# The second feed-forward of a fused three-layer block with seven half-token products in place of four for each two by two weight tiles

## The chip, the core and the metric

The kernel runs as one launch on one core of a Trainium2 chip. The core has a matrix engine (TensorE, PE in the profile, with its weight loads as PEld), VectorE (DVE), ScalarE (ACT), GpSimd (POOL) and SyncE (SP), which issues most DMA transfers. Data lies in SBUF, 128 partitions wide; matmuls write to eight PSUM banks of 128 x 512 float32, and GpSimd doesn't read those. Engines run on their own and meet at semaphores. The metric is the device time of one execution in microseconds; before the change it was 1668.25 us, the median of 3 runs (1667.75 to 1669.43).

## What is computed

A batch of 256 tokens of width 1024 goes through an LRU layer and an attention layer, each with modulation from a conditioning vector and a feed-forward of hidden width 2816, then through a third layer of three mixers (a recurrence, a pooling, an attention) and 16 experts. All data are float32. The part that is changed is the feed-forward of the second layer (layer 1):

```python
D_FF = -(-8 * D_MODEL // (3 * 256)) * 256          # 2816

def swiglu(h, w_gate, w_up, w_down):
    return (jax.nn.silu(h @ w_gate) * (h @ w_up)) @ w_down
...
    h = modulate(rmsnorm(x, norm_ffn[l]), sh_f, sc_f)
    x = x + g_f[:, None, :] * swiglu(h, ffn_w_gate[l], ffn_w_up[l], ffn_w_down[l])
```

## The kernel before

Activations are held transposed: `xT` (the residual) and `hT` (the normed input) are 8 tiles of 128 features by 256 tokens, `hid` is 22 such tiles. A weight matrix is cut into 128x128 tiles; one matmul has a weight tile as its stationary operand and 256 tokens as its moving one, and sums over the tiles k of a column in one PSUM bank.

Weights come from DRAM in the order in which they are used, packed in chunks of 16 tiles (1 MB). SyncE loads the chunks into a ring of 6 slots, in order (`sync_program`); `Feed.tile` hands the next tile to PE and, at a chunk's first tile, lets PE wait for the slot's semaphore `filled`. A slot is loaded again when the engine that owned its last chunk has passed `freed` (PE) or `freed_v` (VectorE). Some chunks are VectorE's: the modulation vectors are multiplied there, with 128x1024 multiply-adds straight from the ring (`mod_vectors`), two a step, and PE then sums the partial results over the partitions with 8 one-column matmuls (`add_partitions`). One of these vectors, the last, runs beside the second feed-forward: four steps and the sum, placed by the argument `fill`. Each expert chunk goes to one of 22 slots, the 16 beside the ring being parts of the arena and of tensors that are free by then.

`ffn` (in `tensor_program`, `scalar_program` and `vector_program`) runs over the 22 hidden columns f: 8 matmuls for gate and 8 for up into banks 2(f%2) and 2(f%2)+1. ScalarE takes a tanh of the gate's bank, VectorE two multiply-adds (line 1774) that leave `hid[f]`; PE waits for `ffn_hid` of two columns before. Column 0 uses inputs that are scaled but not yet normed, so that PE needn't wait for the norm (`scaled_column`). Then `residual` runs over the 8 output columns with 22 matmuls each, and VectorE adds each bank to `xT`; ScalarE squares it for the next norm. GpSimd has no part in it; its next work, some memsets, waits for the end of this feed-forward (`s.res`).

The attention stands before, the input projection of the third layer behind it. A helper records each operation, so most instructions carry one line: 506 matmul, 1354 activation, 1768 tensor-tensor, 1774 scalar-tensor-tensor, 2488 GpSimd's tensor-tensor.

## Time and profile before

| | |
|---|---|
| median of 3 runs | 1668.25 us |
| span of the profiled execution | 1663.0 us |
| PE busy | 1475.3 us (89%) |
| PEld busy (beside PE) | 1125.7 us (68%) |
| DVE busy | 584.2 us (35%) |
| ACT busy | 273.8 us (16%) |
| POOL busy | 69.4 us (4%) |
| DMA, mean over the span | 244 GB/s |

The profile is of one execution, whose span is 1663.0 us; the median of the runs is 5.25 us longer than that span. A busy share is an average over stages with different limits, so the slices and windows tell more than the table: each digit of a slice is a tenth of it. A matmul's recorded duration holds its way through the array and overlaps the next one's; the distance from one start to the next, or a window's length over the count in it, is what it takes in a row. A float32 product shows as two passes, each with a weight load.

### The profile page before, as it was taken

How to read it: one execution, taken by the hardware profiler on the slowest of the kernel's cores; microseconds unless marked ns; L12 is line 12 of the kernel's file. 1: busy time of each engine (PE TensorE's matmuls, PEld its weight loads, DVE VectorE, ACT ScalarE, POOL GpSimd, SP SyncE). 2: the span in 40 equal slices, each digit the busy share in tenths (PEclk: the TensorE clock that was granted, in tenths of full speed). 3: DMA queues.
4: the chain of work that ended last, by engine and by line, in shares of the span. 5: the costliest groups of instructions: out<-in, count | busy, mean ns of one | idle time of the engine just before them, and what ended most of it. 6: DMA issues, size and time to landing. Idle time of an engine off the chain costs nothing.

```text
span 1663.0 us, 25562 instructions
## 1 busy us (share of the span) xinstructions
PE 1475.3 (89%) x11176; PEld 1125.7 (68%) x11176; DVE 584.2 (35%) x1242; ACT 273.8 (16%) x655; POOL 69.4 (4%) x101
## 2 busy tenths in 40 slices
PE   6999999999999999999988899999997667666664
PEld 4888888888788888888776777887853223223221
DVE  3976544345245111136747632324221000000001
ACT  3152100001231000002333432221200000000001
POOL 0041000000000000000111113000000000000000
PEclk8999999999999999999999999999998777878777
DMA  9946878876335444444100002334999999999996
GB/s 386 351 150 232 326 278 306 324 300 257 127 108 222 177 152 152 152 152 149 55 27 27 27 27 76 127 108 174 395 364 420 420 420 419 420 420 420 419 420 278
DMA packets 57775, 405.94 MB, mean 244 GB/s; under 512 B 6200, under 2 KB 8504, under 8 KB 9152
## 3 DMA queue, kind: packets, MB, share of 16 engines
q1 hardware_dynamic: 52832, 381.97, 58.4%
q10 hardware_dynamic: 4832, 22.33, 3.4%
q8 instruction: 89, 1.46, 0.4%
q14 instruction: 22, 0.18, 0.0%
HBM read 403.21 MB, written 1.06 MB: 243 GB/s over the span
## 4 chain that ended last, share of the span: by engine, by line
PE 63%; DMA 24%; DVE 9%; ACT 2%; issue 1%; POOL 1%; SPq 0%; DVEq 0%; POOLq 0%
PE bank L506 62%; DMA arena<-weights 11%; DMA weight_ring<-weights 10%; DVE arena L1768 3%; DVE arena L1774 3%; DMA residual_T<-weights 2%; ACT arena L1354 1%; DVE arena L1932 1%; PE bank L513 1%; DVE arena L1771 1%; POOL arena L2488 1%; DVE ies_modulation_rows_rstd L2241 0%; DMA arena<-x 0%; ACT L1354 0%; DVE arena L2179 0%
## 5 line engine op out<-in xcount | busy, mean ns | idle before, releaser
L506 PE MATMUL bank<-normed_T,weight_ring 128*128 128x256 f32 x2528 | 574.8, 383 | 5.2 <-ACT arena L1354 2.4
L506 PEld LDWEIGHTS bank<-normed_T,weight_ring 128*128 128x128 f32 x2528 | 473.4, 190 | 75.6 <-ACT arena L1354 5.5
L506 PE MATMUL bank<-arena 64*64 64x64 f32 (+6 forms) x4438 | 316.9, 309 | 74.5 <-DMA arena<-weights 54.9
L506 PE MATMUL bank<-arena,weight_ring 128*128 128x256 f32 (+1 forms) x1568 | 348.1, 380 | 1.1 <-DVE arena L1774 0.6
L506 PEld LDWEIGHTS bank<-arena 64*64 64x64 f32 (+4 forms) x4438 | 216.0, 140 | 173.6 <-DMA arena<-weights 69.6
L506 PEld LDWEIGHTS bank<-arena,weight_ring 128*128 128x128 f32 x1568 | 295.3, 190 | 41.8 <-DVE arena L1774 1.0
L1354 ACT ACTIVATE arena<-bank 128x256 f32<-128x256 f32 (+3 forms) x288 | 109.3, 382 | 1013.2 <-PE bank L506 673.5
L1774 DVE SCALAR_TENSOR_TENSOR arena<-arena,bank 128x256 f32<-128x256 f32 x105 | 44.2, 421 | 221.1 <-PE bank L506 130.3
L1774 DVE SCALAR_TENSOR_TENSOR ies_modulation_rows_rstd<-ies_modulation_rows_rstd,bank 128x256 f32<-128x256 f32 x32 | 13.5, 421 | 277.7 <-ACT ies_modulation_rows_rstd L1354 154.6
L1774 DVE SCALAR_TENSOR_TENSOR arena<-weight_ring,silu_c,arena 128x1024 f32<-128x1024 f32 x77 | 98.9, 1284 | 2.4 <-DVE arena L1774 0.4
L506 PE MATMUL bank<-weight_ring,arena 128*32 128x256 f32 (+1 forms) x576 | 56.5, 454 | 26.0 <-DMA weight_ring<-weights 25.9
L506 PE MATMUL bank<-arena,ies_modulation_rows_rstd 128*32 128x256 f32 x640 | 53.6, 480 | 22.4 <-DMA arena<-weights 17.4
L2488 POOL TENSOR_TENSOR arena<-arena 128x256 f32<-128x256 f32 (+5 forms) x71 | 57.1, 814 | 301.9 <-ACT arena L1354 164.2
L506 PEld LDWEIGHTS bank<-weight_ring,arena 128*32 128x32 f32 (+1 forms) x576 | 22.6, 125 | 55.7 <-DMA weight_ring<-weights 33.9
L1774 DVE SCALAR_TENSOR_TENSOR residual_T<-bank,modulation,residual_T 128x256 f32<-128x256 f32 x32 | 15.5, 484 | 126.6 <-PE bank L506 126.5
L1354 ACT ACTIVATE arena<-arena 128x256 f32<-128x256 f32 (+4 forms) x115 | 51.2, 478 | 41.9 <-POOL arena L2488 14.4
L506 PEld LDWEIGHTS bank<-arena,ies_modulation_rows_rstd 128*32 128x32 f32 x640 | 21.3, 131 | 52.3 <-DMA arena<-weights 29.4
L506 PE MATMUL bank<-weight_ring,ies_modulation_rows_rstd 128*32 128x256 f32 (+1 forms) x416 | 41.3, 537 | 12.8 <-DMA weight_ring<-weights 10.5
L1354 ACT ACTIVATE normed_T<-residual_T 128x256 f32<-128x256 f32 x40 | 16.2, 415 | 206.4 <-DVE residual_T L1774 203.2
L1768 DVE TENSOR_TENSOR arena<-arena 128x256 f32<-128x256 f32 (+3 forms) x99 | 47.1, 489 | 7.0 <-ACT arena L1354 3.9
L2458 DVE COPY ies_modulation_rows_rstd<-bank 128x256 f32<-128x256 f32 x16 | 6.8, 425 | 116.6 <-PE bank L506 116.6
L1768 DVE TENSOR_TENSOR arena<-arena,bank 128x512 f32<-128x512 f32 (+1 forms) x44 | 28.9, 661 | 48.8 <-PE bank L506 48.5
(152 smaller groups left out, 707.5 us busy)
## 6 DMA issues: line engine op xcount, KB each, us to landing
weight_ring<-weights SPq DMA_DIRECT2D x238, 1024.0 KB, 6.3
arena<-weights SPq DMA_DIRECT2D x110, 1024.0 KB, 27.4
arena<-weights ACTq DMA_DIRECT2D x14, 1024.0 KB, 22.2
normed_T<-weights SPq DMA_DIRECT2D x7, 1024.0 KB, 27.5
residual_T<-weights SPq DMA_DIRECT2D x7, 1024.0 KB, 27.8
arena<-packed ACTq DMA_DIRECT2D x1, 2721.5 KB
arena<-bias_by_distance ACTq DMA_DIRECT2D x2, 1024.0 KB, 18.5
arena<-x SPq DMA_DIRECT2D x1, 1024.0 KB, 5.0
```

The source lines that it names most:

```text
L506: return e.matmul(out, lhsT, rhs, start=start, stop=stop, skip_group_check=True)
L513: return e.transpose(out, in_, ident[0:n, 0:n])
L1354: return e.activation(out, in_, f, **kw)
L1768: return e.tensor_tensor(out, a, b, op)
L1771: return e.tensor_scalar(out, a, s1, s2, op0, op1) if s2 is not None else e.tensor_scalar(out, a, s1, None, op0)
L1774: return e.scalar_tensor_tensor(out=out, in0=a, scalar=sc, in1=b, op0=op0, op1=op1)
L1932: e.reciprocal(m.rg[:, o], m.rg[:, o]).then_inc(s.gate_sig, 1)
L2458: e.tensor_copy(m.ye, B[3][:, 0:QW]).then_inc(s.e_y, 1)
L2488: return e.tensor_tensor(out, a, b, op)
```

## The change

For two by two weight tiles W (rows k and k+1, columns n and n+1) and the two halves of the tokens, `ffn` forms eight half products: four tiles by two halves. The new `ffn_of_sevens` forms seven, of sums and differences on both sides, and joins them into the same four outputs (Winograd's form of Strassen's scheme):

- The tokens' sides: four sums for each block of two tiles, on VectorE (`half_sums`), for `hT` once, for `hid` as each pair of its columns is done.
- The weights' sides: four differences for each block, on GpSimd, straight from the ring into two buffers `w_sums`, one subtraction of 128x1024 and two of 128x512 for a chunk of four blocks. Three of the seven products use weights as they are, four use differences.
- The products: 128 columns each, into four plus three quarters of two banks. PE first does the three plain products of a chunk's four blocks, then waits for GpSimd's `seven_w`, then does the other four.
- The outputs: ScalarE copies the first product out of its bank (`first_product`), VectorE joins the rest with four additions (`join`).

Three pairs of banks go round. Of gate and up the first two columns stay as they were (`PLAIN`), the other 20 go in 10 pairs; each pair is two groups (gate, up) of four blocks, one chunk each. Of down the first six columns go in three pairs of 11 blocks, the last two stay. The chunks must begin at a block, so the stream is padded twice by 8 tiles, before this feed-forward and before `w_branch_attn_2`: one chunk more in all. GpSimd's wait for the end of the stage comes behind its subtractions.

On PE the second column onwards of the feed-forward before, 16 products for each hidden column:

```order
L506 MATMUL bank<-arena,weight_ring 128x257 x14
L506 MATMUL bank<-normed_T,weight_ring 128x256 x128
L506 MATMUL bank<-packed_consts,arena 128x1 x8
L506 MATMUL bank<-normed_T,weight_ring 128x256 x208
L506 MATMUL bank<-arena,weight_ring 128x256 x177
```

and in the changed kernel, with the first chunk of the first pair (`arena` as the weight is GpSimd's buffer, as the moving side VectorE's sums):

```order
L597 MATMUL bank<-arena,weight_ring 128x257 x14
L597 MATMUL bank<-normed_T,weight_ring 128x256 x16
L597 MATMUL bank<-normed_T,weight_ring 128x128 x2
L597 MATMUL bank<-arena,weight_ring 128x128
L597 MATMUL bank<-normed_T,weight_ring 128x128 x2
L597 MATMUL bank<-arena,weight_ring 128x128
L597 MATMUL bank<-normed_T,weight_ring 128x128 x2
L597 MATMUL bank<-arena,weight_ring 128x128
L597 MATMUL bank<-normed_T,weight_ring 128x128 x2
L597 MATMUL bank<-arena,weight_ring 128x128
L597 MATMUL bank<-arena 128x128 x3
L597 MATMUL bank<-normed_T,arena 128x128
```

The products of 256 columns give way to twelve plain products of 128 and then sixteen with differences, of which the first four are shown.

On DVE one pair of the changed kernel, the second, between two of the vector's steps (`gate_exp` is the semaphore of ScalarE's copy, `gelu` that of a join, `filled2` a ring slot):

```order
L1983 TENSOR_TENSOR arena<-bank,arena 128x2x128 [waits v_link,gate_exp,seven_sum]
L1983 TENSOR_TENSOR arena<-bank,arena 128x256 [waits v_link] x2
L1983 TENSOR_TENSOR arena<-bank,arena 128x128
L1989 SCALAR_TENSOR_TENSOR arena<-arena 128x512 [waits seven_sum,ffn_tanh,gelu,v_link]
L1983 TENSOR_TENSOR arena<-bank,arena 128x2x128 [waits gate_exp]
L1983 TENSOR_TENSOR arena<-bank,arena 128x256 [waits v_link] x2
L1983 TENSOR_TENSOR arena<-bank,arena 128x128
L1989 SCALAR_TENSOR_TENSOR arena<-arena 128x512 [waits gelu,v_link]
L1983 TENSOR_TENSOR arena<-arena 128x128 [waits v_link]
L1983 TENSOR_TENSOR arena<-arena 128x128
L1983 TENSOR_TENSOR arena<-arena 128x128 [waits v_link] x2
L1989 SCALAR_TENSOR_TENSOR arena<-weight_ring,silu_c,arena 128x1024 [waits v_link,filled2]
```

Before, the same two hidden columns were four multiply-adds of 128x256 with a bank as one input.

On POOL, behind the LRU's last products, where the memsets stood before:

```order
L2793 TENSOR_TENSOR arena<-arena 128x256 [waits g_link]
L2793 TENSOR_TENSOR arena<-weight_ring 128x1024 [waits filled3]
L2793 TENSOR_TENSOR arena<-weight_ring,arena 128x512 [waits g_link] x2
L2793 TENSOR_TENSOR arena<-weight_ring 128x1024 [waits filled4]
L2793 TENSOR_TENSOR arena<-weight_ring,arena 128x512 [waits g_link] x2
L2793 TENSOR_TENSOR arena<-weight_ring 128x1024 [waits seven_sum,filled0]
L2793 TENSOR_TENSOR arena<-weight_ring,arena 128x512 [waits g_link] x2
```

The first two chunks' differences wait for their weights alone, from the third on for the products of the chunk two before as well.

The core of the diff:

```diff
+SEVEN = (1,)
+BLOCKS = 4
+PLAIN = 2
+PAIRS = (KF - PLAIN) // 2
+SEVEN_COLS = 6
+DOWN_BLOCKS = KF // 2
+GROUP_BANKS = ((5, 4), (0, 1), (2, 3))
+N_GROUPS = len(GROUP_BANKS)
+P1, P2, P6 = 0, P, 2 * P
+P7, P5, P4, P3 = 0, P, 2 * P, 3 * P
...
+    def sevens_tiles(self, name, blocks, columns):
+        self.tile(name, 2 * blocks[0], columns[0])
+        self.n -= 1
+        self.chunks[self.mine].pop()
+        nb, j = len(blocks), self.n % TPC
+        assert j + 4 * nb <= TPC
+        for dk, dn in ((0, 0), (0, 1), (1, 1), (1, 0)):
+            self.chunks[self.mine] += [(name, 2 * b + dk, columns[i] + dn) for i, b in enumerate(blocks)]
+        self.n += 4 * nb
+        slot, fill, _ = PLACES[self.mine]
+        return self.m.slots[slot][:, j * P:(j + 4 * nb) * P], slot, fill
...
+    def pad(self):
+        left = -self.n % TPC
+        self.chunks[self.mine] += self.chunks[self.mine][-1:] * left
+        self.n += left
+        self.over += left > 0
...
+    def seven_products(name, blocks, columns, part, sums, banks, first, last, before_block=lambda b: None):
+        w, slot, fill = feed.sevens_tiles(name, blocks, columns)
+        nb = len(blocks)
+        feed.sevens.append((w, slot, fill, nb))
+        q = len(feed.sevens)
+        raw, t = tiles(w, P), tiles(m.w_sums[(q - 1) % 2], P)
+        runs = [list(g) for _, g in itertools.groupby(range(nb), lambda i: columns[i])]
+        for run in runs:
+            for i in run:
+                b = blocks[i]
+                before_block(b)
+                one, two = B[banks(columns[i])[0]], B[banks(columns[i])[1]]
+                s_ = tiles(sums[b], P)
+                feed.sevens_begun(mm(one[:, P1:P1 + P], raw[:, i, :], part(2 * b, 0), first(b), last(b)))
+                mm(one[:, P2:P2 + P], raw[:, 3 * nb + i, :], part(2 * b + 1, 0), False, last(b))
+                mm(two[:, P3:P3 + P], raw[:, 2 * nb + i, :], s_[:, 3, :], first(b), last(b))
+            if run is runs[0]:
+                e.wait_ge(s.seven_w, WEIGHTS0 + q)
+            for i in run:
+                b = blocks[i]
+                one, two = B[banks(columns[i])[0]], B[banks(columns[i])[1]]
+                s_ = tiles(sums[b], P)
+                mm(two[:, P5:P5 + P], t[:, i, :], s_[:, 0, :], False, last(b))
+                mm(two[:, P7:P7 + P], t[:, nb + i, :], s_[:, 2, :], False, last(b))
+                mm(one[:, P6:P6 + P], t[:, 2 * nb + i, :], s_[:, 1, :], False, last(b))
+                ins = mm(two[:, P4:P4 + P], t[:, 3 * nb + i, :], part(2 * b + 1, 1), False, last(b))
+            ins.then_inc(s.seven_sum, 1)
+        feed.sevens_done()
+    def ffn_of_sevens(layer, norm_in, h_at, norm_out, fill):
...
+        at = SEVEN.index(layer)
+        groups = JOINED0 + at * (2 * PAIRS + SEVEN_COLS // 2)
+        for p in range(PAIRS):
+            for half, name in enumerate(("gate", "up")):
+                g = 2 * p + half
+                if g == 0:
+                    e.wait_ge(s.seven_h, HALVES0 + at + 1)
+                if g >= N_GROUPS:
+                    e.wait_ge(s.joined, groups + g - N_GROUPS + 1)
+                elif g:
+                    e.wait_ge(s.ffn_hid, hid_before(layer) + g)
+                seven_products(f"ffn_{name}{layer}", range(KD // 2), [PLAIN + 2 * p] * (KD // 2), lambda k, t: hT[:, k, t * P:(t + 1) * P],
+                               m.h_sums, lambda n: GROUP_BANKS[g % N_GROUPS], lambda b: b == 0, lambda b: b == KD // 2 - 1)
...
+            fill(p)
+        todo = [(b, n) for n in range(0, SEVEN_COLS, 2) for b in range(DOWN_BLOCKS)]
+        pair = [None]
+        def banks(n):
+            return GROUP_BANKS[(2 * PAIRS + n // 2) % N_GROUPS]
+        def before_block(b):
+            if b == 0:
+                pair[0] = 0 if pair[0] is None else pair[0] + 1
+                e.wait_ge(s.joined, groups + 2 * PAIRS - N_GROUPS + 1 + pair[0])
+            if pair[0] == 0:
+                e.wait_ge(s.seven_hid, HIDDEN0 + at * DOWN_BLOCKS + b + 1)
+        for i in range(0, len(todo), BLOCKS):
+            some = todo[i:i + BLOCKS]
+            seven_products(f"ffn_down{layer}", [b for b, _ in some], [n for _, n in some], lambda k, t: m.hid[:, k, t * P:(t + 1) * P],
+                           m.hid_sums, banks, lambda b: b == 0, lambda b: b == DOWN_BLOCKS - 1, before_block)
+        for n in range(SEVEN_COLS, KD):
+            if n == SEVEN_COLS:
+                e.wait_ge(s.joined, groups + 2 * PAIRS + 1)
...
-    ffn(1, NORM_FFN1, 4 * KD, NORM_FINAL, lambda f: steps(last, f < PER_VECTOR or f == KD), lambda n: None)
+    feed.pad()
+    ffn_of_sevens(1, NORM_FFN1, 4 * KD, NORM_FINAL, lambda p: steps(last, p <= PER_VECTOR))
...
+        def first_product(g, segment, bank):
+            e.wait_ge(s.seven_sum, segment)
+            if g:
+                e.wait_ge(s.joined, JOINED0 + g)
+            act(m.p1, B[bank][:, P1:P1 + P], ACT.Copy).then_inc(s.seven_p1, 1)
+        n_before = at * (2 * PAIRS + DOWN_SEGMENTS)
+        for g in range(2 * PAIRS):
+            first_product(groups + g, n_before + g + 1, GROUP_BANKS[g % N_GROUPS][0])
+            if g % 2 == 0:
+                if g == 0:
+                    e.wait_ge(s.ffn_hid, tanhs + PLAIN)
+                else:
+                    e.wait_ge(s.seven_hid, HIDDEN0 + at * DOWN_BLOCKS + g // 2 + 1)
+                e.wait_ge(s.joined, JOINED0 + groups + g + 1)
+                act(m.sig_, m.joined[0], ACT.Tanh, scale=0.5).then_inc(s.ffn_tanh, 1)
...
+    def half_sums(out, x, sem):
+        link(tt(out[0], x(1, 0), x(1, 1), ALU.add))
+        link(tt(out[2], x(0, 0), x(1, 0), ALU.subtract))
+        link.wait()
+        link(tt(out[1], out[0], x(0, 0), ALU.subtract))
+        link.wait()
+        tt(out[3], x(0, 1), out[1], ALU.subtract).then_inc(sem, 1)
+    def join(banks, half):
+        g = next(groups_done)
+        one, two = B[banks[0]], B[banks[1]]
+        out, step = m.joined[half], (8 - 4 * half) * P
+        at = m.joined_at + half * 4 * P
+        ends = tiles(m.area[:, at:at + 2 * step], step)[:, :, 0:P]
+        e.wait_ge(s.seven_p1, FIRST0 + g)
+        link(tt(ends, tiles(one[:, P2:P6 + P], P), m.p1.unsqueeze(1).to_broadcast([P, 2, P]), ALU.add))
+        link.wait()
+        link(tt(tiles(m.u34, P), tiles(two[:, P7:P5 + P], P), m.u2.unsqueeze(1).to_broadcast([P, 2, P]), ALU.add))
+        link.wait()
+        link(tt(out[:, P:3 * P], two[:, P4:P3 + P], m.u34, ALU.add))
+        tt(out[:, 3 * P:4 * P], two[:, P5:P5 + P], m.u34[:, 0:P], ALU.add).then_inc(s.joined, 1)
+        link.wait()
+        e.wait_ge(s.joined, JOINED0 + g)
+        return out
...
+        def hidden_sums(b):
+            half_sums([m.hid_sums[b][:, i * P:(i + 1) * P] for i in range(4)], lambda t, j: m.hid[:, 2 * b + j, t * P:(t + 1) * P], s.seven_hid)
+        e.wait_ge(s.ffn_hid, hids + PLAIN)
+        hidden_sums(0)
+        for p in range(PAIRS):
+            f = PLAIN + 2 * p
+            for half in range(2):
+                g = 2 * p + half
+                e.wait_ge(s.seven_sum, before + g + 1)
+                if half:
+                    e.wait_ge(s.ffn_tanh, hids + PLAIN + p + 1)
+                    link(stt(m.sig_, m.sig_, 1.0, m.joined[0], ALU.add, ALU.mult))
+                join(GROUP_BANKS[g % N_GROUPS], half)
+            link(stt(m.hid[:, f:f + 2, :], tiles(m.sig_, T), 0.5, tiles(m.joined[1], T), ALU.mult, ALU.mult))
+            link.wait()
+            hidden_sums(p + 1)
+            fill(p)
+        next_norm()
+        def joined(n):
+            if n >= SEVEN_COLS:
+                return None
+            if n % 2 == 0:
+                stop = before + 2 * PAIRS + PAIR_ENDS[n // 2]
+                e.wait_ge(s.seven_sum, stop)
+                join(GROUP_BANKS[(2 * PAIRS + n // 2) % N_GROUPS], 0)
+            return m.joined[0][:, n % 2 * T:(n % 2 + 1) * T]
+        residual(m.mods(layer, 5), norm_out, joined=joined)
...
+        for c in range(n_chunks):
+            q = at * n_chunks + c
+            w, slot, fill, nb = sevens[q]
+            n, t = nb * P, m.w_sums[q % 2]
+            e.wait_ge(s.filled[slot], 16 * fill)
+            if c >= 2:
+                e.wait_ge(s.seven_sum, ends[c - 2])
+            link(tt(t[:, 0:2 * n], w[:, n:3 * n], w[:, 0:2 * n], ALU.subtract))
+            link.wait()
+            link(tt(t[:, 2 * n:3 * n], w[:, 2 * n:3 * n], t[:, 0:n], ALU.subtract))
+            link.wait()
+            tt(t[:, 3 * n:4 * n], w[:, 3 * n:4 * n], t[:, 2 * n:3 * n], ALU.subtract).then_inc(s.seven_w, 1)
+    e.wait_ge(s.res, res_before(4))
```

## Rows read from the trace of the kernel before

**Rows 1.** The page: engines' busy time, and PE, clock, DMA and GB/s in 40 slices.

```profile
PE 1475.3 (89%) x11176; PEld 1125.7 (68%) x11176; DVE 584.2 (35%) x1242; ACT 273.8 (16%) x655; POOL 69.4 (4%) x101
...
PE   6999999999999999999988899999997667666664
...
DMA  9946878876335444444100002334999999999996
GB/s 386 351 150 232 326 278 306 324 300 257 127 108 222 177 152 152 152 152 149 55 27 27 27 27 76 127 108 174 395 364 420 420 420 419 420 420 420 419 420 278
```

**Rows 2.** The chain of waits in order of time: start us, us, what.

```profile
481.71 281.38 PE bank L506 x1314
...
1152.16 47.08 PE bank L506 x240
...
1248.52 27.61 DMA residual_T<-weights
```

**Rows 3.** Windows, feed-forward: us, PE, PEld, DVE, ACT, POOL busy (x), granted clock, DMA share, GB/s.

```profile
507.20:521.30 14.10, 14.10 (x67) 12.27 (x66) 10.01 (x21) 6.20 (x13) 0.00 (x0) 1.00 0.38 132
521.30:661.20 139.90, 139.90 (x657) 123.37 (x657) 24.90 (x50) 7.68 (x20) 0.00 (x0) 1.00 0.50 181
661.20:737.20 76.00, 76.00 (x353) 66.91 (x353) 11.95 (x30) 4.20 (x8) 0.00 (x0) 1.00 0.43 152
```

**Rows 4.** Groups by form within 521.3 to 661.2, on PE, PEld and ACT.

```profile
L506 PE MATMUL bank<-normed_T,weight_ring 128*128 128x256 f32 x640 | 138.5, 379 | 0.0
...
L506 PEld LDWEIGHTS bank<-normed_T,weight_ring 128*128 128x128 f32 x639 | 121.3, 190 | 16.5
...
L1354 ACT ACTIVATE arena<-bank 128x256 f32<-128x256 f32 x20 | 7.7, 384 | 132.2 <-PE bank L506 132.2
```

**Rows 5.** Timeline of PE from 569: start us, us, what.

```profile
569.46 1.84 PE L506 MATMUL bank<-packed_consts,arena 128*128 128x1 f32 x16
```

**Rows 6.** Windows where the DMA-bound stretch begins (columns as in rows 3).

```profile
1200.00:1216.00 16.00, 14.80 (x121) 11.71 (x124) 7.65 (x29) 6.15 (x14) 0.65 (x2) 1.00 0.68 264
1216.00:1250.00 34.00, 30.78 (x498) 17.78 (x494) 5.21 (x16) 2.38 (x7) 0.00 (x0) 1.00 1.01 409
1250.00:1650.00 400.00, 265.80 (x2946) 111.98 (x2937) 29.89 (x81) 13.13 (x33) 0.00 (x0) 0.79 1.00 416
```

**Rows 7.** Window over the experts' first gather (columns as in rows 3).

```profile
1210.86:1214.44 3.58, 3.57 (x32) 3.58 (x32) 1.05 (x5) 0.60 (x1) 0.00 (x0) 1.00 0.68 284
```

**Rows 8.** Groups by form on POOL, whole span.

```profile
L2488 POOL TENSOR_TENSOR arena<-arena 128x512 f32<-128x512 f32 x25 | 27.1, 1085 | 85.9 <-ACT arena L1354 83.1 <-DVE arena L1768 2.8
L2488 POOL TENSOR_TENSOR arena<-arena 128x256 f32<-128x256 f32 x36 | 24.0, 672 | 215.4 <-DVE arena L1768 132.9 <-ACT arena L1354 81.1
```

**Rows 9.** Groups by form on DVE, whole span.

```profile
L1774 DVE SCALAR_TENSOR_TENSOR arena<-weight_ring,silu_c,arena 128x1024 f32<-128x1024 f32 x77 | 98.9, 1284 | 2.4 <-DVE arena L1774 0.4
...
L1768 DVE TENSOR_TENSOR arena<-bank,arena 128x256 f32<-128x256 f32 x57 | 20.8, 418 | 23.3 <-PE bank L506 23.2
...
L1768 DVE TENSOR_TENSOR arena<-bank,arena 128x128 f32<-128x128 f32 x8 | 2.3, 291 | 11.3 <-PE bank L506 11.3
```

**Rows 10.** Timeline of the LRU stage, DVE and POOL, from 84.

```profile
84.07 1.79 POOL L2488 TENSOR_TENSOR arena<-arena 128x512 f32<-128x512 f32 x2 [3.04 <-ACT arena L1354]
...
84.33 2.08 DVE L1774 SCALAR_TENSOR_TENSOR arena<-arena 128x256 f32<-128x256 f32 x2 [1.04 <-ACT arena L1354]
...
85.95 0.73 POOL L2502 TENSOR_SCALAR arena<-arena 128x256 f32<-128x256 f32 x1
...
90.23 0.41 POOL L2502 TENSOR_SCALAR arena<-arena 128x256 f32<-128x256 f32 x1
...
92.22 0.95 DVE L1774 SCALAR_TENSOR_TENSOR arena<-arena 128x512 f32<-128x512 f32 x2
```

**Rows 11.** Timeline of DVE at the feed-forward's first column.

```profile
516.75 0.42 DVE L1768 TENSOR_TENSOR arena<-arena 128x256 f32<-128x256 f32 x1
```

**Rows 12.** The page's DMA issues: KB each, median us from issue to landing.

```profile
weight_ring<-weights SPq DMA_DIRECT2D x238, 1024.0 KB, 6.3
```

More of the change, by code:

```diff
@@ L468, in __init__ @@
         self.pe, self.m, self.s = pe, m, s
-        self.chunks, self.owners, self.vectors = [], [], {v: [] for v in VECTORS}
+        self.chunks, self.owners, self.vectors, self.sevens = [], [], {v: [] for v in VECTORS}, []
         self.n, self.over = 0, 0
@@ L1195, in tensor_program @@
     fill(fill.left)
+    feed.pad()
     e.wait_ge(s.o_out, 2 * n_items)
@@ L1370, in shift, with squares @@
             act(dst[:, k, :], dst[:, k, :], ACT.Identity, bias=vec[:, k:k + 1]).then_inc(s.h, 1)
-    def squares(norm):
-        for n in range(KD):
+    def squares(norm, first=0, stop=KD):
+        for n in range(first, stop):
             e.wait_ge(s.xT, 8 * norm + n + 1)
@@ L1503, in scalar_program @@
     squares(NORM_FFN1)
-    ffn(1, NORM_FFN1, NORM_FINAL, lambda f: None)
+    ffn_of_sevens(1, NORM_FFN1, NORM_FINAL)
     e.wait_ge(s.both, BOTH["sum"])
@@ L1858, in add_square, with residual @@
             ins.then_inc(s.normed, 1)
-    def residual(gate, norm, before=lambda n: None, behind=lambda n: None, bank=lambda n: n % 4):
+    def residual(gate, norm, before=lambda n: None, behind=lambda n: None, bank=lambda n: n % 4, joined=lambda n: None):
         for n in range(KD):
             before(n)
-            e.wait_ge(s.res, next(res_done))
-            stt(xT[:, n, :], B[bank(n)][:, 0:T], gate if isinstance(gate, float) else gate[:, n:n + 1], xT[:, n, :], ALU.mult, ALU.add).then_inc(s.xT, 1)
+            out = joined(n)
+            if out is None:
+                e.wait_ge(s.res, next(res_done))
+                out = B[bank(n)][:, 0:T]
+            stt(xT[:, n, :], out, gate if isinstance(gate, float) else gate[:, n:n + 1], xT[:, n, :], ALU.mult, ALU.add).then_inc(s.xT, 1)
             if not (norm == NORM_FFN0 and n < 4):
@@ L1993, in ffn @@
         residual(m.mods(layer, 5), norm_out, behind=fill_down)
+    groups_done = itertools.count(1)
+    def half_sums(out, x, sem):
[21 more added lines that the diff above has]
+        return out
@@ L2050, in vector_program, with weigh @@
     last = mod_vectors(10)
-    def weigh(f):
-        steps(last, f < PER_VECTOR or f == KD)
-        if f == PER_VECTOR:
+    def weigh(p):
+        steps(last, p <= PER_VECTOR)
+        if p == PER_VECTOR + 1:
             g = col("final_norm", 0, KD)
@@ L2613, in _ @@
         def _(e):
-            pool_program(e, m, s)
+            pool_program(e, m, s, feed.sevens)
         @block.sync
```

120 lines of the change are left out of this document (115 added, 5 removed).

## The prediction, made before the changed kernel ran

> **What bounds the kernel now.** I read the page first: PE is busy in 89% of the span, and its slices show two regimes, PE at 9 up to about 1200 us and then DMA at 9 with 420 GB/s up to the end [rows 1]. The chain of waits says the same from the end backwards: DMA from 1248.52 on, PE before it, with one unbroken piece of PE from 481.71 to 763 that holds the whole second feed-forward [rows 2]. So I read that stretch by windows: between 507.2 and 737.2 PE is busy for all of 230.0 us at the full granted clock, 2.4 GHz, while POOL does nothing and DVE is busy for 46.9 [rows 3]. Nothing waits there; the stretch lasts as long as its matmuls stand in a row. A product is recorded as two passes, each a weight load and a matmul: 320 products show as 640 matmuls of 256 columns [rows 4]. Without the 1.84 us of small sums at 569 [rows 5] the 139.9 us of gate and up hold 640 passes at 215.7 ns, and the 76.0 us of down 352 passes (176 products) at 215.9. I take 215.8.
>
> **Does a microsecond saved there reach the end?** The last regime is DMA-bound, so I looked at how it begins. Between 1200 and 1216 the DMA share is 0.68, the queues have room; from 1216 it is 1.00 or over [rows 6]. Those loads go into buffers that PE's work of 1152 to 1248 sets free, where the chain leaves DMA for PE [rows 2]. All of that comes behind the second feed-forward, so the saturated stretch moves with it, one to one. The change also streams one chunk more, 1 MB: 2.4 us at 420 GB/s if it fell into the saturated stretch. Its second padding stands ahead of the 96 tiles of the last branch and output projections, which filled whole chunks before too, so the extra chunk is streamed before them, where the DMA slices stand at 2 and 3 [rows 1]. I take 0 and keep 2.4 for the range.
>
> **The matmuls.** In place of 8 passes of 256 columns, a two by two block of weight tiles has 14 passes of 128 columns. Everything hangs on what such a pass takes when each has a weight load of its own. The trace has that: the 32 passes from 1210.86, each 128 columns on its own 128x128 weight, take 3.58 us, 111.9 ns each, with 32 weight loads beside them [rows 7]. Half of 215.8 would be 107.9, so this is a little over the columns alone, and the small sums of rows 5 say why: with a single column moved, 16 passes still take 1.84 us, at most 115 each, so weight loads of 128 columns come at nearly this pace and no faster. I take 111.9; the lower bound is 107.9. A block then goes from 8 x 215.8 = 1726 ns to 14 x 111.9 = 1567, 159 less. Gate and up have 80 blocks (10 pairs of columns, 4 blocks deep, two matrices), down 33 (3 pairs, 11 deep): 113 x 0.159 = **18.0 us**, of which 12.7 in gate and up and 5.3 in down. The two plain columns of gate and up (to 521.3) and the last two of down (19.0 us) stay.
>
> **GpSimd's differences.** One 128x1024 and two 128x512 subtractions per chunk of four blocks. A 128x512 takes 1085 ns, a 128x256 672 [rows 8]; the 1024 lies between 1.09 and 2.17 us, and on the same slope it is 1.91. With 0.2 for the two links a chunk costs 4.3 us. PE spends 4 x 1.567 = 6.27 us on a chunk and needs the differences after 24 of its 56 passes, 2.7 us in; POOL may start when the chunk two before is done. So it has 6.27 + 2.7 = 9.0 us for 4.3. Hidden; it costs from 9.0 on. Behind a late POOL only its next chunk is queued.
>
> **VectorE.** It now joins the seven products: 3 x 0.42 + 0.29 = 1.55 us a group from rows that read a bank [rows 9], two groups a pair; two 128x512 products at about 0.6 (0.95 with a 256 one [rows 10]); four 128x128 sums of the hidden at about 0.29. That is 5.5 us a pair, and 8.1 with the two 1.28 us steps for the modulation vector [rows 9] that the first four pairs carry. A pair takes PE 12.5 us, and PE waits for a join only three groups later. Before the first group the sums of the normed input must be there: VectorE is free at 517.2 [rows 11], four 128x512 sums are some 2.5 us, and PE ends its second plain column at 521.3. ScalarE copies one 128x128 product a group and has 132 of 140 us free [rows 4]. The modulation vector's last sum on PE comes one pair, 12.5 us, behind VectorE's last step for it. The vector's chunks sit in the ring of six: SyncE issues in order, so one freed 8.1 us after its pair holds back the next load, which lands 6.3 us later [rows 12], 14.4 against the 18.8 at which POOL first wants it. All this I cost at 0; what VectorE needs over 12.5 us a pair would be PE's.
>
> Here the trace warns. The same two VectorE products (512 and 256 columns, inputs in SBUF) take 0.95 us at 92.22 and 2.08 at 84.33, where GpSimd works for 1.79 + 0.73 us [rows 10]: 1.13 lost beside 2.52. GpSimd is slower too, its 0.41 us operation takes 0.73. The Trainium skill, "SBUF — State Buffer", section "Who interferes with whom", states the rule: a VectorE instruction with two SBUF inputs and a GpSimd instruction that reads SBUF contend for one port, and whoever issues first blocks the other. The trace agrees. The hidden's sums, the 512-column products and the vector steps are such instructions; the joins read a bank. At the measured loss, 0.45 of GpSimd's time, the 8.6 us of a pair cost VectorE 3.9: 12.0 of 12.5 in the first four pairs, 9.4 in the others. I keep 0 for it, and 5 us for the range.
>
> **Waits.** Each of the 29 chunks has two places where PE asks a semaphore. The 20 columns of before asked too and lost nothing, but behind passes of 216 ns. With 112 a weight load has less to hide behind; a start without a load ahead costs about one pass more, 0.1 us, some 58 times: 0 to 6 us. I take **1 us**, nearer the row without loss.
>
> **The sum.** -18.0 + 1 = -17.0. The profiled span, 1663.0, becomes 1646.0. The median of 1668.25 lies 5.25 over that span, which I leave: **1651.3 us**.
>
> **Rivals.** (a) Weight loads are not hidden behind passes this short. A load lasts 190 ns [rows 4]; if passes followed at that distance, a block would take 14 x 190 = 2660 ns, 934 more, and 113 of them 105.5 us: 1773.8. The change loses from 123.3 ns a pass on (1726 / 14), only 11 over the measured 111.9. For it: in rows 5 the loads alone set nearly the same pace. Against it: 32 passes at 111.9 in a row [rows 7]. The Trainium skill, "TensorE: Matmul & The Clock Gate", section "Back-to-back issue gap", speaks for it: 81 ns a matmul of 128 columns in a sustained stream with its loads, against 56 alone; as an estimate from that page, 1.45 times the columns' time, the change would end some 60 us slower than before. Rows 7 do not agree: 111.9 is 1.04 times 107.9.
> (b) VectorE and GpSimd take turns wholly and VectorE loses each time: 8.1 + 8.6 = 16.7 us a pair in the first four, 14.1 in the other six, against 12.5. PE then waits 4 x 4.2 + 6 x 1.6 = 26.4 us, and the gain of 18.0 becomes a loss of 8.4: 1676.7. It decides from 12.5 us a pair on, and is worse than before from 13.8 (twice 6.9). Against it: under half of GpSimd's time was lost [rows 10].
> (c) Waits at the chunks' borders and the port together take 5 to 14 us: 1656 to 1665.
> (d) The seven products give little, or the gain is swallowed behind the stage: about 1668. Against it rows 2 and 6.
> (e) A pass takes the columns alone, 107.9: 24.4 us less, 1643.9. Against it rows 7.
>
> **How the numbers follow.** The forecast, 1647 to 1656, has 0.70; (a) 0.04; (b) 0.06; (c) 0.12; (d) 0.04; (e) 0.04. A measurement of this kernel can tell about 0.2%, 3.3 us, from no change. Faster by more than that: 0.70 + 0.04 and 0.10 of (c), 0.84; the same: (d) and the rest of (c), 0.06; slower: (a) and (b), 0.10. The range leaves out (a), (b), (d) and the far ends of (c) and (e): 1645 to 1663.
>
> **What would show it.** Right: 128-column passes start near 521 and come every 112 ns, gate and up end near 648 and down near 719 instead of 737, PE stays above 98% busy in it, POOL is busy for about 4.3 of every 6.3 us, and all behind is the old profile moved by 17 us. Wrong: passes over 115 ns (a); PE idle, ended by a join or by the differences (b, c); a shorter feed-forward with a DMA-bound stretch that doesn't start earlier (d).

## The result, and the profile of the changed kernel

| | before | changed |
|---|---|---|
| time, median of 4 runs each | 1668.0 us (1666.56 to 1669.43) | 1655.51 us (1652.26 to 1657.52) |
| ratio | | 0.9926, 95% interval 0.9912 to 0.994 |
| span of the profiled execution | 1663.0 us | 1654.3 us |
| the second feed-forward in it | 229.75 us | 221.37 us |

The kernel became 12.5 us faster where 17.0 were forecast. The time lies in the range, 4.2 us over the predicted 1651.3 and at the upper end of the forecast's own 1647 to 1656. So the direction was right, but the profile shows that the gain came out very differently from the sum: slightly more was won on the matmuls than forecast, and about half of it was lost again.

The page of the changed kernel, to be held against [rows 1]: PE's share fell only from 89% to 88%, and POOL has 138 us more of work than before.

```profile
PE 1460.7 (88%) x11854; PEld 1136.7 (69%) x11854; DVE 683.7 (41%) x1362; ACT 278.3 (17%) x668; POOL 207.6 (13%) x188
...
PE   6999999999999989999998899999987666566665
...
PEclk8999999999999989999999999999998788888777
```

Each slice is 41.4 us. Slice 15 (579 to 620) is the only one in the long unbroken piece of PE in which the clock shows an 8. To see why, I cut the feed-forward from the same two landmarks in both kernels: from the matmuls of the normed input on the constants, with which it begins, to the first matmul of the norm behind it. First the window of the kernel before (columns as in [rows 3]):

```profile
507.69:737.44 229.75, 229.75 (x1073) 202.41 (x1073) 46.81 (x101) 17.75 (x40) 0.20 (x1) 1.00 0.47 168
```

Then those of the changed kernel, the whole stage and three pieces of it:

```profile
508.13:729.50 221.37, 215.71 (x1751) 211.40 (x1751) 145.21 (x221) 22.21 (x53) 129.54 (x82) 0.98 0.48 176
584.19:590.10 5.91, 0.28 (x3) 0.09 (x1) 5.84 (x3) 0.00 (x0) 5.67 (x4) 0.84 0.00 0
590.10:598.40 8.30, 8.28 (x39) 8.28 (x39) 5.39 (x15) 0.80 (x2) 0.92 (x1) 0.50 0.87 333
598.40:715.00 116.60, 116.60 (x1024) 116.03 (x1024) 72.79 (x108) 10.36 (x25) 76.56 (x51) 1.00 0.46 166
```

The stage is 8.4 us shorter, and all of its loss is in the second and third piece. For 5.9 us PE does next to nothing, while DVE and POOL both work for nearly all of it. Then the granted clock is 0.50, the 1.2 GHz level, for 8.3 us: 39 operations that take 4.15 us longer than at the full clock. In the piece behind that PE is busy without a gap. POOL, DVE and PE in the changed kernel's timeline around it (start us, us, what):

```profile
574.28 2.36 POOL L2793 TENSOR_TENSOR arena<-weight_ring 128x1024 f32<-128x1024 f32 x1
...
574.81 2.37 DVE L1989 SCALAR_TENSOR_TENSOR arena<-arena 128x512 f32<-128x512 f32 x1 [0.86 <-ACT arena L1534]
...
584.60 5.46 DVE L1989 SCALAR_TENSOR_TENSOR arena<-weight_ring,silu_c,arena 128x1024 f32<-128x1024 f32 x2
584.61 2.34 POOL L2793 TENSOR_TENSOR arena<-weight_ring 128x1024 f32<-128x1024 f32 x1
587.03 3.98 POOL L2793 TENSOR_TENSOR arena<-weight_ring,arena 128x512 f32<-128x512 f32 x2
...
590.12 3.58 PE L597 MATMUL bank<-packed_consts,arena 128*128 128x1 f32 x16 [5.66 <-DVE arena L1989]
```

PE waits for DVE's last step of the modulation vector, the two 128x1024 products, and then makes its 16 small sums. These take 3.58 us where [rows 5] have 1.84. The two products take 5.46 us, against 2 x 1.28 in [rows 9].

So the books of the stage are: 1582 passes of 128 columns in place of the 256 ones gave 18.5 us (shown below, in a run without the loss), the standing took 5.7 and the half clock behind it 4.2; 18.5 - 9.9 = 8.6, and 8.4 were measured.

What lies behind the stage moved with it: the span is 8.7 us shorter. The medians differ by 12.5. The other 3.8 are in which executions were profiled. In all runs that list both, the time is 1.8 to 2.2 us over the span. So the profiled execution of the kernel before took about 1665 us (an estimate from its span), some 3 less than its median; that of the changed kernel took 1656.3, 0.8 more than its median. The prediction took the 5.25 between span and median over unchanged, and with it those 3 us.

### The profile page after: what moved, and what is told of

Same layout as the page of the kernel before. It is cut to its first block, busy times and chain, and to the rows that moved or that the text cites. A ratio compares the mean times of both kernels' runs of the same rounds, so it can differ in the third digit from the quotient of the medians.

```text
span 1654.3 us, 27199 instructions
## 1 busy us (share of the span) xinstructions
PE 1460.7 (88%) x11854; PEld 1136.7 (69%) x11854; DVE 683.7 (41%) x1362; ACT 278.3 (17%) x668; POOL 207.6 (13%) x188
## 4 chain that ended last, share of the span: by engine, by line
PE 64%; DMA 23%; DVE 9%; ACT 1%; SPq 1%; issue 1%; DVEq 0%; ACTq 0%
PE bank L597 63%; DMA arena<-weights 13%; DMA weight_ring<-weights 8%; DVE arena L1983 4%; DVE arena L1989 3%; DMA residual_T<-weights 2%; SPq L2908 1%; PE bank L604 1%; ACT arena L1534 1%; DVE arena L1986 1%; DVE ies_modulation_rows_rstd L2546 0%; DMA arena<-x 0%; ACT L1534 0%; DVE arena L2484 0%; DVE arena L2488 0%
## 5 line engine op out<-in xcount | busy, mean ns | idle before, releaser
L597 PE MATMUL bank<-normed_T,weight_ring 128*128 128x256 f32 (+1 forms) x2208 | 487.3, 369 | 5.7 <-ACT arena L1534 2.9
L597 PE MATMUL bank<-arena 64*64 64x64 f32 (+6 forms) x5182 | 416.5, 305 | 75.6 <-DMA arena<-weights 56.0
L597 PEld LDWEIGHTS bank<-normed_T,weight_ring 128*128 128x128 f32 x2208 | 396.1, 192 | 60.0 <-ACT arena L1534 6.4
L597 PEld LDWEIGHTS bank<-arena 64*64 64x64 f32 (+4 forms) x5182 | 307.1, 148 | 174.8 <-DMA arena<-weights 69.7
L597 PE MATMUL bank<-arena,weight_ring 128*128 128x256 f32 (+2 forms) x1662 | 346.4, 358 | 0.5 <-DVE arena L2676 0.5
L1534 ACT ACTIVATE arena<-bank 128x256 f32<-128x256 f32 (+4 forms) x291 | 107.9, 373 | 989.7 <-PE bank L597 649.2
L2793 POOL TENSOR_TENSOR arena<-weight_ring 128x1024 f32<-128x1024 f32 (+1 forms) x29 | 69.2, 2388 | 430.1 <-DMA weight_ring<-weights 370.6
L1983 DVE TENSOR_TENSOR arena<-bank,arena 128x256 f32<-128x256 f32 (+2 forms) x173 | 63.6, 396 | 79.2 <-PE bank L597 41.2
L1989 DVE SCALAR_TENSOR_TENSOR arena<-arena 128x128 f32<-128x128 f32 (+3 forms) x118 | 71.8, 654 | 24.2 <-PE bank L597 16.0
L2793 POOL TENSOR_TENSOR arena<-weight_ring,arena 128x512 f32<-128x512 f32 (+1 forms) x58 | 69.5, 1198 | 4.5
```

What stands on the lines that cost most here:

```text
L597: return e.matmul(out, lhsT, rhs, start=start, stop=stop, skip_group_check=True)
L1534: return e.activation(out, in_, f, **kw)
L1983: return e.tensor_tensor(out, a, b, op)
L1989: return e.scalar_tensor_tensor(out=out, in0=a, scalar=sc, in1=b, op0=op0, op1=op1)
L2793: return e.tensor_tensor(out, a, b, op)
```

## Why VectorE was late

Two things can be read from the changed kernel. The first is how VectorE and GpSimd meet. In the fence above GpSimd begins a 128x1024 subtraction at 574.28 and ends it at 576.64. VectorE begins a 128x512 product, both inputs in SBUF, at 574.81. Alone it takes 0.69 us (experiments below); here it ends at 577.18, 0.54 us after GpSimd's end. It did nearly all of its work when GpSimd had finished, not beside it. This is the rule that the prediction cites, the Trainium skill, "SBUF — State Buffer", section "Who interferes with whom": whoever issues first holds the port. The trace agrees, and not in this one instruction alone: of VectorE's operations with both tensors in SBUF, all 17 products of 128x512 that begin inside a subtraction of GpSimd's in this feed-forward end 0.54 to 0.55 us after its end, all nine 128x128 sums 0.15 us after it and all four 128x1024 products 1.08 us.

The second is VectorE's pace. Its timeline in the changed kernel, the first join of each of the pairs 1 to 4 (one joins line stands for four operations):

```profile
546.97 1.54 DVE L1983 TENSOR_TENSOR arena<-bank,arena 128x256 f32<-128x256 f32 x4 [0.21 <-DVE arena L1989]
...
559.09 1.54 DVE L1983 TENSOR_TENSOR arena<-bank,arena 128x256 f32<-128x256 f32 x4 [0.21 <-DVE arena L1989]
561.50 2.36 DVE L1989 SCALAR_TENSOR_TENSOR arena<-arena 128x512 f32<-128x512 f32 x1 [0.86 <-ACT arena L1534]
...
572.41 1.54 DVE L1983 TENSOR_TENSOR arena<-bank,arena 128x256 f32<-128x256 f32 x4 [0.21 <-DVE arena L1989]
...
579.89 4.79 DVE L1983 TENSOR_TENSOR arena<-arena 128x128 f32<-128x128 f32 x4
...
590.28 1.54 DVE L1983 TENSOR_TENSOR arena<-bank,arena 128x256 f32<-128x256 f32 x4 [0.21 <-DVE arena L1989]
```

From first join to first join the pairs take 12.1, 13.3 and 17.9 us, against TensorE's 12.5. The last one is pair 3, whose four sums of the hidden (four 128x128 operations) take 4.79 us and whose step takes 5.46. In each pair VectorE also stands for 0.86 us until ScalarE has the tanh, and for 0.21 behind a step. Neither wait was in a term of the sum.

This gives a **theory**: GpSimd's subtractions hold VectorE up; its last step is then too late for the one place where TensorE asks for it soon; and the standing costs a second time through the clock. The main **rivals**: VectorE with GpSimd is simply the bound of these pairs, so that the loss would move to the next wait if this one were gone; or VectorE is slow for another reason, such as the doubled rate of weight loads.

## The experiments

The second and third columns are of each kernel's profiled execution, between the landmarks used above. A ratio is to runs of the kernel before on the same chip, whose medians were 1668.0 beside the changed kernel, 1667.2 for the four with a later, earlier or spread sum or no differences, and 1666.52 for the other three.

| kernel | feed-forward, us | PE busy in it, us | median, us | ratio to before (95%) |
|---|---|---|---|---|
| before | 229.75 | 229.75 | 1668.0 | |
| changed | 221.37 | 215.71 | 1655.51 | 0.9926 (0.9912 to 0.994) |
| changed, once more | 221.84 | 216.19 | 1655.6 | 0.9935 (0.9922 to 0.9949) |
| last sum one pair later | 211.91 | 211.75 | 1650.22 | 0.9899 (0.9886 to 0.9913) |
| last sum one pair earlier | 227.36 | 215.55 | 1664.82 | 0.9985 (0.9976 to 0.9994) |
| steps spread | 211.29 | 211.29 | 1647.13 | 0.9883 (0.9869 to 0.9896) |
| no differences | 211.29 | 211.29 | 1648.25 | 0.9888 (0.9873 to 0.9903) |
| spread, slower differences | 246.17 | 220.06 | 1682.67 | 1.0097 (1.0083 to 1.0111) |
| spread, all of down in sevens | 213.37 | 209.66 | 1652.14 | 0.9913 (0.9899 to 0.9926) |

### The last sum one pair later

```diff
-    ffn_of_sevens(1, ..., lambda p: steps(last, p <= PER_VECTOR))
+    ffn_of_sevens(1, ..., lambda p: steps(last, p < PER_VECTOR or p == PER_VECTOR + 1))
```

VectorE's `weigh` has the same change, and its test `p == PER_VECTOR + 1` becomes `p == PER_VECTOR + 2`.

> The modulation vector's last sum on TensorE comes one pair of columns (12.5 us) later, VectorE's steps stay where they are. Theory: in the changed kernel TensorE stood for 5.8 us before that sum because VectorE, slowed by GpSimd, ended the last step at 590.06 and not by 584.2, and ran 40 of its operations at half clock behind it for another 4.2 us; 10.0 us of the 18.0 went there. With the sum later, TensorE asks at about 597 and does not stand there; what is left is a join that ends about 1.4 us after the group that needs its banks (590.4). So 8 to 10 us less than the changed kernel: about 1646 to 1648 in its runs. Rival, VectorE with GpSimd is simply the bound of the first four pairs: the standing moves to the next join, TensorE stands for about as long, and the time stays within 2 us of 1655.5.

The window over the stage and the only wait of PE in it:

```profile
511.39:723.30 211.91, 211.75 (x1751) 207.45 (x1751) 146.59 (x221) 22.10 (x53) 129.13 (x82) 1.00 0.51 184
```

```profile
PE bank L597 <- DVE arena L1983: 0.2, 1, 0.2
```

The stage is 9.5 us shorter than the changed kernel's, and the median 5.3 us lower. The standing did not move to the next join: PE waits once, for 0.2 us, where 1.4 were expected. VectorE is as busy as before (146.6 us against 145.2), so nothing about its speed had to change. That speaks for the theory and against a general bound as the cause, though the 0.2 us show that VectorE was only just in time at this join. The median is 2 us over the upper end of what was expected, although the stage did what it should. The profiled execution is the median one, and most of the rest lies ahead of the stage: it begins at 511.39, 2.2 us later than with the spread steps below (509.16), and 2.1 us of that are longer waits of PE for its first weights (7.7 us against 5.6).

### The steps spread over eight pairs

```diff
-    ffn_of_sevens(1, ..., lambda p: steps(last, p <= PER_VECTOR))
+    ffn_of_sevens(1, ..., lambda p: steps(last, p % 2 == 0))
```

`weigh` likewise, its test now `p == 2 * PER_VECTOR + 1`. The vector's chunks move in the weight stream along with the steps.

> The vector's four steps go to pairs 0, 2, 4 and 6 and its last sum behind pair 8, in place of pairs 0 to 3 and pair 4. Theory: VectorE needs 13.3 us for a pair with a step and 10.2 without beside GpSimd, 11.8 on the mean and under TensorE's 12.5, so it does not fall behind; TensorE stands nowhere between 521 and 715, the clock stays at 2.4 GHz, and the stretch is 10.0 us shorter than in the changed kernel: about 1645.5. Rival, VectorE with GpSimd is the bound wherever a step stands: some us of standing per step stay, about 1650 to 1655.

```profile
509.16:720.45 211.29, 211.29 (x1751) 207.31 (x1751) 146.25 (x221) 21.86 (x53) 128.53 (x82) 1.00 0.50 185
```

PE is busy for the whole stage at the full clock. This is the number that the matmuls alone are worth: 229.75 - 211.29 = 18.46 us. VectorE's three later steps:

```profile
569.12 4.21 DVE L1989 SCALAR_TENSOR_TENSOR arena<-weight_ring,silu_c,arena 128x1024 f32<-128x1024 f32 x2
...
594.14 4.21 DVE L1989 SCALAR_TENSOR_TENSOR arena<-weight_ring,silu_c,arena 128x1024 f32<-128x1024 f32 x2
...
619.15 4.21 DVE L1989 SCALAR_TENSOR_TENSOR arena<-weight_ring,silu_c,arena 128x1024 f32<-128x1024 f32 x2
```

They begin 25.0 us apart, which is TensorE's pace for two pairs, so VectorE does not fall behind. This version is faster than both kernels: 1647.13 us, 8.4 under the changed one.

It also shows whether the gain reaches the end. The windows where the DMA-bound stretch begins, in this kernel (columns as before, the DMA share is the last but one), to be held against [rows 6]:

```profile
1195.00:1205.00 10.00, 10.00 (x155) 6.74 (x154) 0.44 (x2) 1.85 (x4) 0.00 (x0) 1.00 0.74 287
1205.00:1216.00 11.00, 9.39 (x156) 5.13 (x148) 2.18 (x7) 0.00 (x0) 0.00 (x0) 1.00 1.02 423
```

The queues are full from about 1205 on, where [rows 6] still have room between 1200 and 1216. The saturated stretch moved forward as a whole, and the span is 17.5 us shorter, though one chunk more was streamed.

### No differences

```diff
-        raw, t = tiles(w, P), tiles(m.w_sums[(q - 1) % 2], P)
+        raw = t = tiles(w, P)
...
-                e.wait_ge(s.seven_w, WEIGHTS0 + q)
...
-        n_chunks = 2 * PAIRS + DOWN_CHUNKS
+        n_chunks = 0
```

> GpSimd forms no differences and TensorE takes the raw weight tiles in their place, so four of the seven products of each block are not the reference's; the number of matmuls, of weight loads and of VectorE's operations is that of the changed kernel. Theory, VectorE is slow because GpSimd reads SBUF beside it: VectorE's 128x512 products go back from 1.1 to 2.8 us to 0.69, the four 128x128 sums from 3.2 to 1.15, a step's two 128x1024 operations from 4.6 to 2.6, the last step ends before 584, and no standing is left: about 1645.5. Rival, VectorE is slow for another reason, such as the doubled rate of weight loads or the DMA into the ring: the durations stay, the standing stays, 1655.

VectorE's groups by form, from 534 to 640, in the kernel with spread steps (count, then busy us and mean ns), where GpSimd is busy for 84.6 us of the 106:

```profile
L1983 DVE TENSOR_TENSOR arena<-arena 128x128 f32<-128x128 f32 x32 | 31.4, 1001 | 0.8
L1989 DVE SCALAR_TENSOR_TENSOR arena<-arena 128x512 f32<-128x512 f32 x18 | 23.6, 1312 | 12.3 <-ACT arena L1534 6.9 <-PE bank L597 4.5
L1983 DVE TENSOR_TENSOR arena<-bank,arena 128x256 f32<-128x256 f32 x51 | 21.5, 422 | 2.0 <-DVE arena L1989 0.9
L1989 DVE SCALAR_TENSOR_TENSOR arena<-weight_ring,silu_c,arena 128x1024 f32<-128x1024 f32 x7 | 14.5, 2073 | 0.1
```

The same groups in the kernel without differences:

```profile
L1981 DVE TENSOR_TENSOR arena<-bank,arena 128x256 f32<-128x256 f32 x51 | 21.6, 424 | 12.8 <-ACT arena L1532 11.0 <-DVE arena L1987 0.6
L1987 DVE SCALAR_TENSOR_TENSOR arena<-arena 128x512 f32<-128x512 f32 x18 | 12.5, 692 | 40.3 <-PE bank L597 39.3
L1987 DVE SCALAR_TENSOR_TENSOR arena<-weight_ring,silu_c,arena 128x1024 f32<-128x1024 f32 x7 | 9.0, 1284 | 0.1
L1981 DVE TENSOR_TENSOR arena<-arena 128x128 f32<-128x128 f32 x32 | 8.6, 290 | 0.8
```

The counts of these groups are equal, and only operations with all inputs in SBUF changed: the 128x128 sums from 1001 to 290 ns, the 128x512 products from 1312 to 692, the steps from 2073 to 1284. The joins, which read a bank, take 422 and 424. Passes, weight loads and DMA are the same in both, so the rival of the weight loads falls. The windows of this kernel, the stage and the stretch of the groups:

```profile
509.43:720.72 211.29, 211.29 (x1751) 207.30 (x1751) 91.04 (x221) 22.76 (x53) 0.21 (x1) 1.00 0.51 185
...
534.00:640.00 106.00, 106.00 (x952) 106.00 (x951) 54.71 (x130) 9.77 (x25) 0.00 (x0) 1.00 0.55 202
```

The stage is 211.29 us, as with spread steps, while VectorE is busy for 91.0 us in place of 146.3: what GpSimd costs VectorE is then no longer on the path. Against the changed kernel, which has the steps in the same places, the stage is 10.1 us shorter. The median, 1648.25, is 2.8 over the expected 1645.5; its four runs lie 6.3 us apart, and the profiled one, 1651.02, is the longest, so what it lost lies outside the stage.

One more thing is to be seen here, in VectorE's and in PE's timeline of this kernel, the last step and the small sums:

```profile
577.30 2.60 DVE L1987 SCALAR_TENSOR_TENSOR arena<-weight_ring,silu_c,arena 128x1024 f32<-128x1024 f32 x2
```

```profile
585.38 1.84 PE L597 MATMUL bank<-packed_consts,arena 128*128 128x1 f32 x16
```

Even with a VectorE that nothing holds up, the step ends at 579.9 and PE asks at 585.4. The room is 5.5 us, not 12.5.

### The last sum one pair earlier

```diff
-    ffn_of_sevens(1, ..., lambda p: steps(last, p <= PER_VECTOR))
+    ffn_of_sevens(1, ..., lambda p: steps(last, 1 + (p == PER_VECTOR - 1) if p < PER_VECTOR else 0))
```

`weigh` likewise, its test now `p == PER_VECTOR`.

> The vector's last sum on TensorE comes one pair earlier than in the changed kernel (behind pair 3 and not pair 4), with VectorE's steps where they are. Theory: TensorE asks at about 572 for what VectorE ends at 586 to 590, so it stands for 15 to 18 us in place of 5.8, and then runs at half clock for about as long as before (4 to 5 us): 9 to 13 us more than the changed kernel, 1664 to 1668. Rival, VectorE's total work is the bound: its work is the same, so the time is too, 1655.5.

PE's wait, and the windows of the stage, of the standing and of what follows it:

```profile
PE bank L597 <- DVE arena L1989: 11.8, 1, 11.8
```

```profile
508.34:735.70 227.36, 215.55 (x1752) 211.37 (x1751) 143.24 (x221) 22.31 (x53) 126.82 (x82) 0.96 0.47 172
...
571.90:584.00 12.10, 0.29 (x3) 0.24 (x2) 10.34 (x17) 0.80 (x2) 7.32 (x5) 0.63 0.47 175
584.00:592.20 8.20, 8.20 (x39) 8.20 (x40) 0.17 (x1) 0.00 (x0) 0.00 (x0) 0.50 0.37 128
```

The direction is the theory's: the same work on VectorE, 6.0 us more in the stage, 9.3 in the medians. The size of the standing was missed, 11.8 us and not 15 to 18. The timelines of VectorE and of GpSimd say why:

```profile
580.04 1.15 DVE L1983 TENSOR_TENSOR arena<-arena 128x128 f32<-128x128 f32 x4
581.10 2.60 DVE L1989 SCALAR_TENSOR_TENSOR arena<-weight_ring,silu_c,arena 128x1024 f32<-128x1024 f32 x2
```

```profile
576.87 2.59 POOL L2793 TENSOR_TENSOR arena<-weight_ring,arena 128x512 f32<-128x512 f32 x2
596.20 2.37 POOL L2793 TENSOR_TENSOR arena<-weight_ring 128x1024 f32<-128x1024 f32 x1 [16.74 <-PE bank L597]
```

With PE standing, GpSimd runs out of free buffers at 579.5, and from then on VectorE's sums take 1.15 us (4.79 in the changed kernel) and its step 2.60 (5.46). It is the same step in the same place of the program, with GpSimd silent. PE and the queues stand here too (DMA share 0.01 from 579.5 to 584), so this alone doesn't show that GpSimd was the reason; the kernel without differences, where PE and the queues work on, does.

The clock behind the standing is 0.50 for 8.2 us and 39 operations. It was 8.3 us and 39 operations after a standing half as long. So the standing of 5.7 us cost about 4.2 more, and the one of 11.8 us no more than that.

### The changed kernel once more

> The changed kernel once more, on the chip of the next two. Theory: TensorE stands once, before the modulation vector's last sum, for 3 to 8 us, as VectorE and GpSimd happen to meet, and runs some 40 operations at half clock behind it; 1652 to 1658 as before, 8 us above the kernel with spread steps. Rival, the 8 us between the two were chips: 1647 to 1650.

```profile
510.44:732.28 221.84, 216.19 (x1751) 211.92 (x1751) 145.19 (x221) 22.20 (x53) 128.71 (x82) 0.98 0.48 176
```

```profile
PE bank L597 <- DVE arena L1989: 5.7, 1, 5.7
```

The standing is there again, at the same place and as long, and the median agrees with the first within 0.1 us. The kernel before takes 1667.2 us on the one chip and 1666.52 on the other. So the gain of the spread steps is not a matter of chips.

### Slower differences

On the kernel with spread steps:

```diff
-            link(tt(t[:, 0:2 * n], w[:, n:3 * n], w[:, 0:2 * n], ALU.subtract))
-            link.wait()
+            for _ in range(2):
+                link(tt(t[:, 0:2 * n], w[:, n:3 * n], w[:, 0:2 * n], ALU.subtract))
+                link.wait()
```

> On the kernel with spread steps, GpSimd forms each chunk's first difference (128x1024) twice, so a chunk takes it 2.37 us more, about 7.3 us. By the prediction's words (hidden up to 9.0 us a chunk) the time stays at 1647. Theory now: with two buffers GpSimd has to keep TensorE's pace of 6.27 us a chunk, 9.0 is only the room of a single chunk, so TensorE waits some 1.0 us for each of the 29 chunks, and more where VectorE holds GpSimd up: 25 to 50 us more, 1672 to 1697.

The window over the stage, the waits of PE in it (us in total, times, longest), and GpSimd's groups from 534 to 700:

```profile
507.68:753.85 246.17, 220.06 (x1752) 212.14 (x1752) 180.49 (x221) 22.20 (x53) 199.27 (x111) 0.99 0.43 159
```

```profile
PE bank L597 <- POOL arena L2793: 26.1, 20, 2.7
```

```profile
L2793 POOL TENSOR_TENSOR arena<-weight_ring 128x1024 f32<-128x1024 f32 x43 | 111.8, 2601 | 1.6
L2793 POOL TENSOR_TENSOR arena<-weight_ring,arena 128x512 f32<-128x512 f32 x43 | 52.1, 1211 | 3.4
```

A chunk now takes GpSimd 2 x 2.60 + 2 x 1.21 = 7.6 us, it is busy for 161 of 166 us, and PE waits 20 times for it, 26.1 us in all. The stage is 34.9 us longer than with spread steps; of the other 8.8 us, two stretches of 3.4 us at half clock account for 3.4, and the rest was not taken apart. The median is 35.5 us higher, and the kernel slower than the one before. The prediction's "it costs from 9.0 on" is wrong: 7.6 already cost. What counts over many chunks is TensorE's 6.27 us a chunk; the 9.0 are only what a single late chunk could have.

### All of the down projection in sevens

On the kernel with spread steps, `SEVEN_COLS = 8` in place of 6; GpSimd's later use of the memory then waits for the last residual.

> On the kernel with spread steps, the last two columns of the down projection are multiplied with seven products too (11 blocks more). Theory: 11 x 0.16 = 1.8 us less on TensorE, but the last two columns now end with ScalarE's copy, a join of 1.5 us and two residuals of 0.9 us that nothing covers, where a plain last column ends with one residual of 0.5: TensorE stands for 2 to 3 us behind the stage and may lose some clock behind that: 0 to 4 us more, 1647 to 1651. Rival, what follows covers the tail: 1645.3.

```profile
509.04:722.41 213.37, 209.66 (x1817) 207.63 (x1817) 151.04 (x225) 22.13 (x54) 140.90 (x87) 1.00 0.50 187
```

```profile
PE bank L597 <- DVE arena L1989: 3.7, 1, 3.7
```

PE's work is 209.66 us and 1.63 less than with spread steps, near the 1.8 expected. But the last join and residuals, which no plain column covers any more, make it stand for 3.7 us, and PE's stretch behind the stage, from the norm's first matmul to the next 128x128 product on the constants, takes 27.2 us against 25.5 with spread steps, 3.4 us of it at the half clock, which makes up the whole difference of 1.7. The median is 5.0 us higher, 1 over the upper end expected. So the change's two plain columns are where they should be.

## The prediction, step by step

**What bounds the kernel, and whether a microsecond reaches the end.** Right. Nothing else limited the stage, and the saturated stretch moved with it.

**The matmuls, 18.0 us.** Right, slightly low: 18.46. In the kernel with spread steps 1580 of the 1582 passes of 128 columns start 109 to 112 ns after the one before, 111.8 on the mean of all, against the 111.9 of [rows 7]. Rivals (a), weight loads exposed, and (e), the columns alone, are both out. The "some 60 us" under (a) don't come out of its own factor: 1.45 x 107.9 is 156 ns a pass, which for the 113 blocks makes 52 us.

**Waits at the chunks' borders, 1 us.** Nothing was lost there; the kernel with spread steps has no wait of PE in the stage.

**GpSimd, 4.3 us a chunk, hidden.** Hidden, yes, but the term was too small. In the changed kernel the 128x1024 takes 2.35 us where VectorE doesn't hold it up, and the bounds were 1.09 to 2.17: the slope from 256 to 512 columns does not go on to 1024, where the time a little more than doubles. With the means of the stage, 2.45 + 2 x 1.23, a chunk takes 4.9 us, a pair 9.8 and not 8.6. And the room of 9.0 was the wrong measure.

**VectorE, cost 0.** This is the term that failed: about 10 us in place of 0. Its parts:

- Its own work was right. Without GpSimd it is busy for 54.7 us between 534 and 640, some 8.5 pairs; 8.5 x 5.5 and the four steps, 9.8, make 57.
- The loss by the port was right as a rate. Over the stage VectorE is busy for 146.25 us with GpSimd's 128.5 beside it and for 91.04 without: 0.43 of GpSimd's time, where [rows 10] gave 0.45. With 9.8 us of GpSimd a pair this is 8.1 + 4.2 = 12.3, nearly all of the 12.5 us that TensorE leaves.
- What was left out is that VectorE also waits. With the 1.07 us a pair for ScalarE and behind a step, 13.4 are needed, and the pairs took 12.1, 13.3 and 17.9.
- The step that let this through is "the modulation vector's last sum on PE comes one pair, 12.5 us, behind VectorE's last step for it". That is the distance in order of issue. VectorE can take up a pair only when its products are there, so its pair runs half a pair or more behind PE's, and the step is the last thing in it. Without any contention 5.5 us are left; the contention took those and 5.9 more, 11.4 over four pairs. The sum asked whether VectorE keeps pace over a pair; it did not ask when its last operation ends and who wants it then.
- Nothing in the sum priced a standing beyond its own length. The half clock behind it made 5.7 us into 10.1 (221.37 - 211.29).

**The rivals.** (c), 5 to 14 us lost to waits and port together, names the right size, and its 1656 to 1665 begins just over the measured time. It had the wait in the wrong place, since no chunk's border cost anything. (b) described what a single instruction does: one that begins inside a subtraction waits until GpSimd's has ended. But not each begins inside one. GpSimd's operations also wait for VectorE's, and the joins' products of 256 columns, near a quarter of VectorE's time (21.5 of 93.7 us between 534 and 640), do not meet it at all. (d) is out.

**The number.** Two errors stand against each other. The stage gained 8.4 us and not 17.0; the medians gained 4.1 us more than the stage, because the profiled execution of before was a short one. Without the second the time would have been near 1660. That it came to lie within the forecast's 1647 to 1656 is luck. Part of what differs between executions lies ahead of the stage, which begins between 507.7 and 511.4 us in the nine profiles; the rest was not examined.

## What to carry to other kernels

When work is moved to an engine beside the critical one, it is not enough that it fits on average: list each place where the critical engine asks for a result of it, and at each work out when the other engine's last operation ends, from the moment its inputs are there. A wait with little room is cheap to move, here by one number, and should be moved before the load on it rises. And price a standing of TensorE above its length: here 5.7 us cost 10.1.

## What the runs showed of the hardware that was not expected

- After a standing of 5.7 us and after one of 11.8 the granted clock was 0.50 for 8.3 and 8.2 us: about the same price, 4.2 us, for both.
- In the changed kernel's feed-forward 30 operations of VectorE with both tensors in SBUF, sums and products of the three widths below, began while GpSimd subtracted. Each ended a fixed time after GpSimd's end, 0.14 to 0.20 us less than it takes alone: 0.15 us for 128x128 (0.29 alone), 0.55 for 128x512 (0.69) and 1.08 for 128x1024 (1.28). The smallest lost most: four 128x128 sums took 4.79 us in place of 1.15, a factor of 4, a step's two 128x1024 products a factor of 1.6 to 2.1.
- With one GpSimd subtraction more a chunk, VectorE's busy time in the stage rose from 146 to 180 us while its work stayed the same.
